# Two recurrences with their steps written out, without the products of a zero state and without the last state updates

## What was changed

Both step loops are written out on all engines. In step 0, DeltaNet's QS and KS products and what reads them are left out, P takes vtok in place of R, and mLSTM's NQ products are left out, the numerator being a copy of NP. In step 4, the transposes of k, the weighted v or k, the S products and the updates of the states are left out. The lists of fills become tables that know which fills a step lacks, and some waits are moved to other fills for it.

```diff
--- before.py
+++ after.py
...
-    def __init__(self, tensor, filled, emptied, fills):
+    def __init__(self, tensor, filled, emptied, fills, left_out):
         self.t, self.filled, self.emptied = tensor, filled, emptied
-        self.order = {f: n for n, f in enumerate(fills)}
-        self.per_step = len(fills)
+        names = [(step, f) for step in range(TT) for f in fills if f not in left_out.get(step, ())]
+        self.before = {name: n for n, name in enumerate(names)}
...
-        wait(eng, self.emptied, step * self.per_step + self.order[fill])
+        wait(eng, self.emptied, self.before[step, fill])
...
     def wait_filled(self, eng, step, fill):
-        wait(eng, self.filled, step * self.per_step + self.order[fill] + 1)
+        wait(eng, self.filled, self.before[step, fill] + 1)
...
-        wait(eng, self.emptied, step * self.per_step + self.order[fill] + 1)
+        wait(eng, self.emptied, self.before[step, fill] + 1)
...
            for x, first in (("Y", ["XY1"]), ("XT", []))]
+FIRST_STEP, LAST_STEP = 0, TT - 1
+DN_LEFT_OUT = {FIRST_STEP: ("QS", "KS"), LAST_STEP: ("kT", "S")}
...
-            body(0, (0, 0), 0)
-            with eng.Fori(0, TT - 1) as i:
-                body(i + 1, (i + 1, i * -1 + (TT - 1)), 1)
+            for step in range(TT):
+                body(step, (step, (TT - step) % TT), min(step, 1))
...
                     for q, d, h0 in QUADS:
-                        if not isinstance(step, int):
-                            A[q].wait_filled(pool, step + -1, "G")
+                        if step > FIRST_STEP:
+                            A[q].wait_filled(pool, step - 1, "G")
...
+                        if step < LAST_STEP:
+                            turn(A[q], step, "kT", lambda h: staged[d][:, 8 + h0 + h, :])
...
                     pe.wait_ge(zeroed, 1) if x == 0 else pe.wait_ge(state_in, 64)
+                    if step > FIRST_STEP:
+                        for q, d, h0 in QUADS:
+                            fill(B[q], step, "QS", lambda h: [(staged[d][:, h0 + h, :], S[x][q][:, h, :])])
+                            fill(A[q], step, "KS", lambda h: [(staged[d][:, 8 + h0 + h, :], S[x][q][:, h, :])])
...
+                        if step > FIRST_STEP:
+                            A[q].wait_filled(pe, step, "KS")
+                        else:
+                            B[q].wait_filled(pe, step, "QK")
+                            B[q].wait_emptied(pe, step, "vT")
                         pe.sem_inc(used[d], 1)
-                        fill(A[q], step, "P", lambda h: [(XT[q][:, h, :], R[q][:, h, :])])
+                        right = R if step > FIRST_STEP else vtok
+                        fill(A[q], step, "P", lambda h: [(XT[q][:, h, :], right[q][:, h, :])])
...
+                        if step < LAST_STEP:
+                            fill(B[q], step, "S", lambda h: [(ktok[q][:, h, :], vs[q][:, h, :])])
...
+                        if step < LAST_STEP:
+                            A[q].wait_filled(act, step, "kT")
+                            act.activation(ktok[q][:], h4(A[q].t[:]), ACT.Copy).then_inc(A[q].emptied, 1)
...
                             c = d * 8 + h0 + h
-                            act.activation(vn[q][:, h, :], A[q].t[:, h * P:(h + 1) * P], ACT.Copy,
...
+                            ex = act.activation(vn[q][:, h, :], A[q].t[:, h * P:(h + 1) * P], ACT.Copy,
+                                                scale=col(k.beta[:], tiles[d], c, c + 1))
+                            if step < LAST_STEP:
+                                ex = act.activation(vs[q][:, h, :], A[q].t[:, h * P:(h + 1) * P], ACT.Copy,
+                                                    scale=col(k.bw[:], tiles[d], c, c + 1))
...
                         if d == 0:
-                            A[q].wait_filled(dve, step, "kT")
+                            B[q].wait_filled(dve, step, "vT")
...
-                        if x == 0 and d == 1:
-                            dve.drain()
...
-                        A[q].wait_emptied(dve, step, "kT")
...
+                    if step > FIRST_STEP:
+                        for q, d, h0 in QUADS:
+                            B[q].wait_filled(dve, step, "QS")
+                            for h in range(4):
...
+                        if step < LAST_STEP:
+                            B[q].wait_filled(dve, step, "S")
+                            for h in range(4):
+                                c = d * 8 + h0 + h
...
+                                                              scalar=col(k.eT[:], tiles[d], c, c + 1),
+                                                              in1=B[q].t[:, h * P:(h + 1) * P], op0=ALU.mult,
+                                                              op1=ALU.add)
...
            "C": ["v23", "NQ1", "NQ3", "S1", "S3"], "D": ["Cbc", "Mbc", "NP0", "NP2"]}
+ML_LEFT_OUT = {FIRST_STEP: [f"NQ{h}" for h in range(4)], LAST_STEP: ["kT"] + [f"S{h}" for h in range(4)]}
...
         def steps(eng, body):
-            body(0, (0, 0), 0, 0, 1)
-            with eng.Fori(0, (TT - 1) // 2) as i:
-                body(i * 2 + 1, (i * 2 + 1, i * -2 + (TT - 1)), 1, 1, i + 1)
-                body(i * 2 + 2, (i * 2 + 2, i * -2 + (TT - 2)), 1, 0, i + 2)
+            for step in range(TT):
+                body(step, (step, (TT - step) % TT), min(step, 1), step % 2, step // 2 + 1)
...
                     for d in range(2):
-                        if not isinstance(step, int):
-                            bank[d]["D"].wait_filled(pool, step + -1, "Cbc")
+                        if step > FIRST_STEP:
+                            bank[d]["D"].wait_filled(pool, step - 1, "Cbc")
...
+                        if step < LAST_STEP:
+                            b["A"].wait_free(pe, step, "kT")
+                            for h in range(4):
+                                mm = pe.transpose(b["A"].t[:, h * P:(h + 1) * P], staged[d][:, 4 + h, :], k.ident)
...
-                            pe.matmul(b[fq].t[:, 0:DA], staged[d][:, h, :], S[x][d][:, h, :], start=True, stop=True
-                                      ).then_inc(b[fq].filled, 1)
+                            if step > FIRST_STEP:
+                                b[fq].wait_free(pe, step, f"NQ{h}")
+                                if h == 0:
...
+                                    b["C"].wait_free(pe, step, "NQ1")
+                                pe.matmul(b[fq].t[:, 0:DA], staged[d][:, h, :], S[x][d][:, h, :], start=True,
+                                          stop=True).then_inc(b[fq].filled, 1)
+                            elif h == 0:
+                                b["B"].wait_emptied(pe, step, "v01")
+                                b["C"].wait_emptied(pe, step, "v23")
...
                                       ).then_inc(b[fp].filled, 1)
-                    for h in range(4):
+                    for h in range(4 if step < LAST_STEP else 0):
...
-                        if not isinstance(step, int):
-                            act.wait_ge(s[d]["kw"], step)
...
+                        if step < LAST_STEP:
+                            b["A"].wait_filled(act, step, "kT")
+                            wait(act, s[d]["kw"], step)
+                            act.activation(ktok[d][:], h4(b["A"].t[:]), ACT.Copy).then_inc(b["A"].emptied, 1)
...
                         b["D"].wait_filled(act, step, "Mbc")
-                        if not isinstance(step, int):
-                            act.wait_ge(s[d]["scalars"], step)
+                        wait(act, s[d]["scalars"], step)
...
                         act.wait_ge(s[d]["expo"], step + 1)
-                        for t4 in (inter, enm, carry, wS):
+                        for t4 in (inter, enm, carry, wS) if step < LAST_STEP else (inter, enm):
...
                         act.drain().then_inc(s[d]["scalars"], 1)
-                    for h in range(4):
+                    for h in range(4 if step > FIRST_STEP else 0):
...
                         dve.wait_ge(s[d]["scalars"], step + 1)
+                        if step == LAST_STEP:
+                            continue
...
+                            b[fp].wait_filled(dve, step, f"NP{h}")
+                            if step == FIRST_STEP:
+                                dve.tensor_copy(nu[d][:, h, :], b[fp].t[:, 0:DA]).then_inc(b[fp].emptied, 1)
+                                continue
...
                                               ).then_inc(b[fp].emptied, 1)
-                    for h in range(4):
+                    for h in range(4 if step < LAST_STEP else 0):
...
```

More of the change, by code:

```diff
@@ L1015, in phase_deltanet @@
         S = [[sb(f"S{'ps'[x]}{q}", [P, 4, P]) for q in range(4)] for x in range(2)]
-        A = [Bank(k.bank[q], k.sem(f"dnA_filled{q}"), k.sem(f"dnA_emptied{q}"), A_FILLS[q % 2]) for q in range(4)]
-        B = [Bank(k.bank[4 + q], k.sem(f"dnB_filled{q}"), k.sem(f"dnB_emptied{q}"), B_FILLS[q % 2]) for q in range(4)]
```

(92 more changed lines are left out.)

## The computation

```python
def gated_delta_scan(q, k, v, beta, g, s0):
...
    def step(s, xs):
        q_i, k_i, g_i, dec_i, wv_i, uk_i = xs
        v_new = wv_i - jnp.einsum('bhlk,bhkv->bhlv', uk_i, s)
        scores = jnp.einsum('bhik,bhjk->bhij', q_i, k_i) * dec_i
        out = (jnp.einsum('bhlk,bhkv->bhlv', q_i * jnp.exp(g_i)[..., None], s)
               + jnp.einsum('bhij,bhjv->bhiv', scores, v_new))
        g_last = g_i[..., -1]
        s = (s * jnp.exp(g_last)[..., None, None]
             + jnp.einsum('bhlk,bhlv->bhkv', k_i * jnp.exp(g_last[..., None] - g_i)[..., None], v_new))
        return s, out
...
def mlstm_scan(q, k, v, log_i, log_f, c0, n0, m0):
...
        num = (inter[..., None] * jnp.einsum('bhlk,bhkv->bhlv', q_i, c_st)
               + jnp.einsum('bhij,bhjv->bhiv', p_ij, v_i))
...
        c_new = carry_decay[..., None, None] * c_st + jnp.einsum('bhl,bhlk,bhlv->bhkv', w_i, k_i, v_i)
...
        x, (s_dn, s_c, s_n, s_m) = trunk_layer(x, cond_ctx, l, p, zero_dn, zero_c, zero_n, zero_m, None)
...
        x, _ = trunk_layer(x, cond, l, p, state_dn[:, l], state_ml_c[:, l], state_ml_n[:, l],
                           state_ml_m[:, l], rows)
```

## The kernel as it stood

| what | us |
|---|---|
| median of 3 runs | 3540.78 (3540.35 to 3541.26) |
| span of the profiled execution | 3540.6 |
| PE busy | 3332.9 (94%) |
| DVE busy | 2341.5 (66%) |
| ACT busy | 1778.2 (50%) |
| DeltaNet step 0, first LT to the next step's first LT (DVE) | 1404.01 to 1470.70 |
| DeltaNet step 1, the same | 1470.70 to 1539.68 |
| mLSTM step 0, first maxC to the next step's first maxC (DVE) | 1748.18 to 1768.96 |
| mLSTM step 4, first maxC to the last o_ml | 1839.06 to 1865.7 |

### One profiled run, no edit

One profiled execution on the slowest core, in us unless ns is written; L12 is line 12 of the kernel. 1 busy time (PEld: TensorE's weight loads), 2 busy tenths in 40 slices (PEclk: granted clock), 3 DMA queues, 4 the chain that ended last, 5 costly groups with the idle time before them and its releaser, 6 DMA issues. The chain is left out here.

```text
span 3540.6 us, 49727 instructions
## 1 busy us (share of the span) xinstructions
PE 3332.9 (94%) x19752; PEld 2737.8 (77%) x19752; DVE 2341.5 (66%) x2542; ACT 1778.2 (50%) x2276; POOL 332.9 (9%) x333
## 2 busy tenths in 40 slices
PE   5899999999999998999887999977999999999995
PEld 0799998989999998998767998865666666666663
DVE  1578557656665665455576334577888888888886
ACT  2444322333333333555555223445777777777774
POOL 0000000011100002322302100000100100010000
PEclk8999999999999999999998999998999999999997
DMA  9422324545555553112334434678999999999998
GB/s 413 153 93 90 143 108 134 177 165 188 182 175 183 179 171 107 37 49 58 118 85 153 157 109 152 251 274 304 376 390 396 394 379 397 395 376 397 397 376 319
DMA packets 181508, 796.78 MB, mean 225 GB/s; under 512 B 17508, under 2 KB 75236, under 8 KB 102116
## 3 DMA queue, kind: packets, MB, share of 16 engines
q1 hardware_dynamic: 163348, 702.44, 53.7%
q0 software_dynamic: 17136, 86.91, 7.4%
q10 hardware_dynamic: 864, 5.27, 0.4%
HBM read 732.10 MB, written 62.46 MB: 224 GB/s over the span
## 5 line engine op out<-in xcount | busy, mean ns | idle before, releaser
L2510 DVE TENSOR_TENSOR expert_lo<-expert_ring,first_expert_hi 128x2048 fp32r<-128x2048 f32 x288 | 660.1, 2292 | 111.8 <-ACT first_expert_hi L2447 108.0
L2447 ACT ACTIVATE first_expert_hi<-expert_ring 128x2048 fp32r<-128x2048 f32 x285 | 546.9, 1919 | 175.1 <-PE bank L2394 175.1
L2393 PE MATMUL bank<-expert_lo,xeT_hi 128*80 128x512 f32 x1024 | 402.0, 393 | 0.0
L468 PE MATMUL bank<-h_hi,part_hi 128*128 128x320 f32 x960 | 301.4, 314 | 8.2 <-DVE part_lo_x L856 4.5
L2392 PE MATMUL bank<-first_expert_hi,xeT_hi 128*80 128x512 f32 x768 | 303.2, 395 | 1.2 <-DVE xeT_lo L2515 1.2
L2394 PE MATMUL bank<-first_expert_hi,xeT_lo 128*80 128x512 f32 x768 | 299.1, 389 | 0.0
L468 PE MATMUL bank<-h_lo,part_hi 128*128 128x320 f32 x960 | 298.2, 311 | 0.0
L856 DVE TENSOR_TENSOR part_lo_x<-part_x,part_hi 128x1024 fp32r<-128x1024 f32 x120 | 149.4, 1245 | 152.5 <-ACT part_hi L680 145.3
L2510 DVE TENSOR_TENSOR expert_lo<-expert_ring,expert_hi 128x2048 fp32r<-128x2048 f32 x96 | 219.6, 2288 | 43.2 <-ACT expert_hi L2447 43.2
L680 ACT ACTIVATE part_hi<-part_x 128x1024 fp32r<-128x1024 f32 x120 | 127.3, 1061 | 217.2 <-PE bank L468 185.2
L468 PE MATMUL bank<-s_hi,part_hi 128*128 128x320 f32 x720 | 226.7, 315 | 3.7 <-DVE part_lo_x L856 3.7
(11 more groups left out here) (405 smaller groups left out, 7812.6 us busy)
## 6 DMA issues: line engine op xcount, KB each, us to landing
expert_ring<-d_wgate SPq DMA_DIRECT2D x128, 1024.0 KB, 7.0
expert_ring<-d_wup_e SPq DMA_DIRECT2D x128, 1024.0 KB, 7.6
expert_ring<-d_wdown SPq DMA_DIRECT2D x128, 1024.0 KB, 10.4
mod_slot<-d_wmod SPq DMA_DIRECT2D x56, 1024.0 KB, 6.9
part_b<-d_win SPq DMA_DIRECT2D x90, 512.0 KB, 3.7
front_ring<-d_wmod SPq DMA_DIRECT2D x40, 1024.0 KB, 8.0
front_ring<-d_win SPq DMA_DIRECT2D x29, 1024.0 KB, 5.0
d_proj<-out_rows POOLq DMA_DIRECT2D x86, 320.0 KB, 2.4
```

The source lines that it names most:

```text
L468: mm = pe.matmul(part_bank[j][:, 0:HALF_T], w, a[:, kk, :], start=(kk == 0 and x == 0), stop=(kk == HALF_K - 1 and x == 2))
L2393: pe.matmul(out[0:CAP, :], a_hi, lo, start=False, stop=False)
L2447: act.activation(w_hi[n % NSPLIT][:], w[:, n % NSLOT].rearrange("p (k n) -> p k n", n=HALF), ACT.Copy).then_inc(s["we_high"], 1)
L2510: dve.tensor_tensor(w_lo[n % NSPLIT][:], w[:, n % NSLOT].rearrange("p (k n) -> p k n", n=HALF), w_hi[n % NSPLIT][:].bitcast(F32), ALU.subt ...
```

## Expected

Both recurrences were taken as serial chains, so work leaving a chain leaves the total. Terms of -7.1, -1.8, -5, -1.9 and -5 us sum to -20.8, with loop savings and code fetching possibly cancelling: 3519 us, range 3511 to 3530.

## Measured

Change in run time: -0.78%.

| what | before, us | after, us |
|---|---|---|
| median of 4 runs | 3540.57 (3539.28 to 3541.26) | 3514.48 (3511.48 to 3517.53) |
| span of the profiled execution | 3540.6 | 3510.9 |
| DeltaNet step 0, first LT to the next step's first LT | 66.69 | 59.28 |
| DeltaNet step 1, the same | 68.98 | 66.44 |
| DeltaNet step 2 | 68.73 | 66.45 |

The ratio is 0.9922 (95% interval 0.9910 to 0.9934), which is 27.6 us; the two medians are 26.1 us apart. The runs after lie 6 us apart, those before 2 us. In the two profiled executions DeltaNet gave 21.6 us and mLSTM 5.5 us, together 27.1. The other 2.6 of the spans' 29.7 us lie elsewhere: 1.8 in the input projection, which the change doesn't touch and which lies ahead of it, and 1.2 in what follows mLSTM's end, less 0.4 between the phases.

A forecast was written before the change was run, and what follows sets the result against it.

The forecast's parts named there:

- DeltaNet's prompt step: DeltaNet's step 0: without QS and KS products, P follows the XTend transposes and ScalarE starts vnew near 1444.2 us, -7.1 us.
- DeltaNet's last step: DeltaNet's step 4: half of the 3.66 us of transposes goes, -1.8 us; its end was forecast separately at -5 us.
- the tail: End of DeltaNet's last step, 1728.60 to 1736.85 us: without vweighted and S, the last sum ends near 1732, -5 us.
- mLSTM's last step: mLSTM's step 4: state updates of 3.51 us go, and kweighted and kT, estimated at another 1.5 us: -5 us.
- mLSTM's prompt step: mLSTM's step 0: numerator sums lose a 0.45 us wait for a scaled copy, four times: about -1.9 us.
- the loops: Step loops' registers and branches go: at most 2 us, as TensorE and VectorE pace the steps; instruction fetching may cost as much.
- The slower end that was feared: TensorE or VectorE waits for new code at eight sample steps, 32 us, about 3552 us; slower by over 0.2%: chance 0.03.

## Looking back

### Why the prediction was right, and which term was mis-sized

The forecast was 3519 us, 21 to 22 us less, in a range of 3511 to 3530; the kernel took 3514.48 us. The main cause of the gain is what was left out at both ends of the two chains: against a kernel with the loops written out and nothing left out, DeltaNet fell from 325.4 to 311.2 us and mLSTM from 118.0 to 112.1 us, 20.2 us together of the 27.1 that the two chains gave. 0.6 of the 20.2 are a race, told below, that the written-out kernel lost in one step. The forecast for this part was 20.8 us; the steps named below gave 19.5 against the written-out kernel. By its terms:

- DeltaNet's prompt step: 7.1 us were forecast from TensorE's 7.31 us of products on a zero state and ScalarE's 7.29 us wait. Against the kernel before the step fell by 7.41 us, against the written-out one by 7.21.
- DeltaNet's last step: 1.8 us for the transposes of k and 5 us for the tail were forecast. The tail from the last step's first R fell from 17.8 to 13.1 us, 4.8 us (4.7 against the written-out kernel). The working of the forecast, four sums 0.97 us apart, gives 4.65 us and was rounded up to 5; they stand 0.9 us apart. The stretch with the transposes fell by 1.6 us against the kernel with nothing left out (66.48 to 64.87).
- mLSTM's last step: 5 us were forecast, 5.36 us measured (5.21 against the kernel with nothing left out). 1.5 us of the forecast were a guess with no row behind it. VectorE's two kweighted operations, with the small one ahead of each, stand from 1849.08 to 1850.78 us in the trace of before, 1.7 us, and the updates take 3.51.
- mLSTM's prompt step: 1.9 us were forecast, 0.75 us measured. The step of the argument was that the numerators would no longer wait. Without the products on the zero state TensorE stands longer between the others, and its clock falls in the middle of them. Timeline of TensorE before:

```profile
1755.86 0.70 PE L1506 MATMUL bank<-ml_vtok,pT 128*128 128x257 f32 x2 [0.97 <-DVE pT L1607]
...
1757.17 0.70 PE L1506 MATMUL bank<-ml_vtok,pT 128*128 128x257 f32 x2 [0.17 <-DVE pT L1607]
```

And after, with windows of the same stretch:

```profile
1732.97 0.67 PE L1521 MATMUL bank<-ml_vtok,pT 128*128 128x257 f32 x2 [1.60 <-DVE pT L1621]
1734.28 4.96 PE L1521 MATMUL bank<-ml_vtok,pT 128*128 128x257 f32 x14 [0.63 <-DVE pT L1621]
```

```profile
1731.00:1733.50 2.50, 0.90 (x3) 1.00 1.20 294
...
1734.50:1736.00 1.50, 1.50 (x5) 0.54 1.05 399
1736.00:1738.00 2.00, 2.00 (x7) 0.50 1.03 393
1738.00:1742.00 4.00, 4.00 (x20) 1.00 1.04 394
```

Before, TensorE stood 0.97 and 0.17 us at these places and kept 1.00. VectorE, free from 1735.65 us, could have ended eight copies of 0.36 us at 1738.5; they ended at 1739.7. Those 1.2 us are the missing ones, as an estimate. The fall stands in both profiles without these products (the changed kernel, and the one with GpSimd forced ahead) and in none of the four with them; no run took the fall away and left the products out.

The term that was mis-sized most is the loops: "at most 2 us" were counted for their registers and branches, given away again for the fetching of code, and writing them out brought 7.4 us. The judgement on registers and branches held: with the loops kept and only the order of two engines changed, DeltaNet took 325.3 us, and 325.4 with all loops written out. What was missed is a race for the masked cuts of LT, of which VectorE makes the first and GpSimd the others: in the loop GpSimd began its first cut 0.01 to 0.02 us ahead of VectorE, whose cut of 0.81 us then took 1.93. TensorE stood 1.66 to 1.91 us instead of 0.79 and ran at half its clock afterwards in three of four steps. Each sample step lost 0.8 us, or 2.1 to 2.4 us with the clock's fall. With the loops kept and GpSimd made to wait for VectorE's cut, the kernel took 3534.77 us against 3541.31; with GpSimd's steps alone written out, 3533.97; with all written out, 3533.06. With GpSimd forced ahead in the changed kernel, 3520.82 against 3514.48. The rows to see it by were in the trace of before, in VectorE's timeline: the same cut took 0.81 us in step 0 and 1.93 in the steps behind it. So it was partly luck that the time lies in the range: the forecast was 4.5 us too high, and the range of 19 us held a gain of 7 that no step of the argument named.

The Trainium skill's page "SBUF — State Buffer", section "SBUF: two separate sides", says that VectorE and GpSimd share a pair of ports, held by whoever starts first for its whole instruction, and that this takes in a VectorE operation with two SBUF inputs against a GpSimd operation that reads SBUF. Both cuts here are of that kind, and the trace agrees: 0.02 us behind the start of GpSimd's 1.31 us VectorE's cut is 1.12 us longer, 0.30 us behind it 0.83 us longer, and it ends 0.64 us behind GpSimd's both times, 0.17 us less than it takes by itself. Behind the start of VectorE's cut GpSimd's takes 1.61 to 1.92 us.

The slower end that was feared, newly fetched code that makes each sample step 4 us longer, didn't show, and no row gave its price: with the loops written out and nothing left out DeltaNet's sample steps are 0.9 to 2.5 us shorter, and mLSTM's steps 1 to 3 together 0.6 us longer, with 1.3 us more in its step 1 and less in the others. In the stretch of that step's numerators the clock is at 1.00 before, at 0.83 with the loops written out and at 0.84 in the changed kernel. It is not due to the code: in the run with all loops kept and only the order changed, mLSTM's step 1 took 23.48 us as well, against 22.21 before. Why the clock falls there or not was not isolated.

### What to carry to other kernels

Work that leaves a serial chain is worth what the rows say, if the wait behind it is read and not only the work's own time; here eight rows gave 20.8 us where 19.5 were measured. Compare one operation's time from step to step: where the same cut takes 0.81 us in one and 1.93 in the next, two engines meet, and one wait that fixes their order may be worth as much as a rewrite. Ahead of taking work from TensorE, ask how long it will then stand, as the next products may run at half the clock.

### What the runs showed of the hardware

- The order of two engines hung on some hundredths of a us: in the loop GpSimd began 0.01 to 0.02 us ahead of VectorE, written out 0.05 us or more behind it in all steps but one. Whether one engine's waits stood in a loop or were written out turned it.
- TensorE's granted clock fell behind waits of 1.57, 1.66, 1.88 and 1.91 us and stayed at full speed behind others of 1.57, 1.59 and 1.66 us. One fall cost 1.3 to 1.6 us in DeltaNet's steps. The Trainium skill's page "TensorE: Matmul & The Clock Gate", section "HAM oscillation — how this bites in real kernels", tells of a matmul kernel whose clock falls again at every wait for a DMA, waits of 3 to 5 us. The trace before agrees in kind, at three of four sample steps; but the waits here are for VectorE and shorter, 1.57 to 1.91 us, and not each of them brought a fall.
- A written-out kernel isn't safe from such a race: in one of ten DeltaNet steps in the two profiles with written-out loops and no added wait, VectorE came 0.44 us late and GpSimd was first.
